# A kernel of 8 cores with a ring of weight slots: all tiles of the first feed-forward are cast into the slots and stored from there

## The edit

The list `FIRST_CASTS` goes and `DIRECT` takes in all 18 tiles of the first feed-forward. The stage `wy` goes with its six DRAM-to-DRAM casts. The tiles 2, 3, 6, 4, 5, 7 are now cast by POOL into their slots (L1766), with the waits that the other tiles of `DIRECT` have, and each gets a store on SP (L1874). Their six loads on SP go. The condition at L1865 loses its second half, since in layer 0 every tile of the image is now stored from a slot.

```diff
-FIRST_CASTS = [0, 1] + ff_tiles(0)
-DIRECT = [("f", 0, j) for j in FIRST_CASTS[:2] + FIRST_CASTS[8:]]
+DIRECT = [("f", 0, j) for j in [0, 1] + ff_tiles(0)]
...
-    for j in FIRST_CASTS[2:8]:
-        later(41.0, "wy", 0, j)
...
-                elif stage == "wy":
-                    j, = a
-                    pool.e.dma_start(out=DAP(wc_d, (5 + j) * 128 * WCOLS, [[WCOLS, 128], [512, 8], [1, 512]]), in_=wsrc(0, ("f", 0, j))
-                                     ).then_inc(*up16("wx%d" % (5 + j), 0))
...
-                    if l or not cast_in(t0):
+                    if l:
                         sp.wait_ge(*at("wx%d" % (image_of(tile) % 23), l))
                     else:
                         sp.wait_ge(*at(slot_of(t0)[0] + "s", t0))
```

## The computation

```python
z = x @ w_in                       # 1024 x 2576, split among four mixers
y = concat(y_a, y_b, y_c, y_d)     # short conv, gated linear attention, Conformer conv, gMLP
x = layer_norm(ALPHA * x + y @ w_out, ln1_g, ln1_b)
h = jnp.square(jax.nn.relu(x @ w_ff1)) @ w_ff2     # 1024 -> 4096 -> 1024
x = layer_norm(ALPHA * x + h, ln2_g, ln2_b)
```

## The kernel as it stood

| | us |
|---|---|
| runs of the kernel | 1677.9, 1682.85, 1685.72; median 1682.85 |
| the profiled execution | 1677.86 |
| its span on the slowest core, 2 | 1676.3 |
| spans of the cores 0 to 7 | 1671.9, 1664.3, 1676.3, 1659.8, 1670.1, 1663.3, 1658.5, 1672.2 |
| TensorE busy on core 2 | 1544.4 (92%) |
| VectorE, ScalarE, GpSimd busy | 859.1, 684.1, 162.9 |
| mean granted clock of TensorE, cores 0 to 7 | 0.978 to 0.983 |
| moved by DMA | 294.48 MB, queue of SP 42.4% and of POOL 26.5% of the 16 engines' span |

### Its profile

The page is one execution under the profiler, slowest core; times in us unless marked ns, Lnnn a source line. Parts: engine busy times, 40 slices in busy tenths (PEclk is TensorE's granted clock), DMA queues, the critical chain, the costliest instruction groups (busy, mean ns, idle before and its releaser), DMA issues.

```text
span 1676.3 us, 29116 instructions; the slowest of 8 cores (1658.5 to 1676.3 us)
## 1 busy us (share of the span) xinstructions
PE 1544.4 (92%) x9762; PEld 793.0 (47%) x9762; DVE 859.1 (51%) x1858; ACT 684.1 (41%) x1268; POOL 162.9 (10%) x184
## 2 busy tenths in 40 slices
PE   4877999999978999999999998999999889999996
PEld 2443544544444544445455544455545445544553
DVE  4661636653664456745365363654554654365325
ACT  3353344265323545336433353335353253344233
POOL 1210101210110111110002010010000100000000
PEclk9998999999989999999999999999999999999998
DMA  9999998876968889997989446434732563424332
GB/s 174 212 164 210 188 231 207 185 204 217 194 142 140 211 254 196 219 169 229 207 205 179 123 166 246 167 107 151 277 127 77 158 226 106 164 101 160 119 125 88
DMA packets 104113, 294.48 MB, mean 176 GB/s; under 512 B 17154, under 2 KB 67842, under 8 KB 80130
## 3 DMA queue, kind: packets, MB, share of 16 engines
q1 hardware_dynamic: 48546, 236.20, 42.4%
q0 software_dynamic: 54720, 56.14, 26.5%
q10 hardware_dynamic: 704, 0.29, 0.1%
HBM read 311.28 MB, written 68.62 MB: 227 GB/s over the span
## 4 chain that ended last, share of the span: by engine, by line
PE 71%; DMA 12%; DVE 8%; issue 5%; ACT 2%; another core or an unknown queue 1%; SPq 1%; POOL 1%; DVEq 0%; ACTq 0%; POOLq 0%
PE pst L873 40%; PE pst L1164 24%; DMA s_fr<-w_in 3%; DVE s_acc L1424 2%; PE pst L1096 2%; DMA wc<-w_ff 2%; DMA s_acc<-x 2%; DMA wc<-s_mr 1%; DMA wc<-s_fr 1%; DMA s_fr<-w_ff 1%; DMA s_fr<-wc 1%; DMA s_mr<-wc 1%; PE pst L1145 1%; SPq L1838 0%
## 5 line engine op out<-in xcount | busy, mean ns | idle before, releaser
L873 PE MATMUL pst<-s_xbF,s_fr 128*128 128x512 bf16 (+1 forms) x2560 | 510.0, 352 | 6.7 <-ACT s_sring L1383 4.7
L1164 PE MATMUL pst<-s_fr,s_hbuf 128*128 128x512 bf16 x2176 | 504.6, 382 | 3.8 <-DMA s_fr<-w_ff 1.2
L873 PEld LDWEIGHTS pst<-s_xbF,s_fr 128*128 128x128 bf16 x2560 | 230.1, 99 | 245.7 <-issue 22.8
L1383 ACT ACTIVATE s_sring<-pst 128x512 f32<-128x512 f32 x320 | 169.6, 533 | 421.0 <-PE pst L873 352.6
L1164 PEld LDWEIGHTS pst<-s_fr,s_hbuf 128*128 128x128 bf16 x2176 | 208.9, 98 | 240.3 <-issue 16.9
L873 PE MATMUL pst<-s_xbM,s_mr 128*128 128x512 bf16 (+1 forms) x1200 | 239.4, 348 | 15.2 <-DMA s_mr<-wc 7.2
L1748 DVE SCALAR_TENSOR_TENSOR s_acc<-s_acc,pst 128x512 f32<-128x512 f32 x204 | 138.4, 685 | 177.0 <-PE pst L1164 176.8
L873 PEld LDWEIGHTS pst<-s_xbM,s_mr 128*128 128x128 bf16 x1200 | 107.4, 98 | 129.0 <-issue 23.4
L1741 DVE TENSOR_TENSOR s_hbuf<-s_sring 128x512 bf16<-128x512 f32 x120 | 73.3, 611 | 163.3 <-ACT s_sring L1383 163.2
L1386 ACT ACTIVATE s_hbuf<-s_sring 128x512 bf16<-128x512 f32 x200 | 113.1, 566 | 19.0 <-ACT s_sring L1383 0.8
L1820 POOL TENSOR_TENSOR s_fst<-s_fst,s_cNH 128x1 f32<-128x1 f32 x68 | 55.4, 815 | 672.0 <-DVE s_fst L1417 672.0
(11 more groups left out here) (203 smaller groups left out, 1250.1 us busy)
## 6 DMA issues: line engine op xcount, KB each, us to landing
s_fr<-wc SPq DMA_DIRECT2D x118, 1024.0 KB, 7.3
s_mr<-wc SPq DMA_DIRECT2D x41, 1024.0 KB, 8.9
wc<-w_ff POOLq DMA_DIRECT2D x22, 1024.0 KB, 35.2
wc<-s_fr SPq DMA_DIRECT2D x15, 1024.0 KB, 9.8
s_fr<-w_ff POOLq DMA_DIRECT2D x10, 1024.0 KB, 13.8
x<-s_acc SPq DMA_DIRECT2D x17, 512.0 KB, 3.7
s_acc<-x SPq DMA_DIRECT2D x17, 512.0 KB, 8.8
s_acc<-xp SPq DMA_DIRECT2D x16, 512.0 KB, 10.0
```

The costliest lines, as they stand in the source:

```text
L873: ins = pe.e.matmul(out, lhsT, rhs, start=start and i == 0, stop=stop and i == len(pieces) - 1, **kw)
L1164: ins = pe.e.matmul(b.c(0, 512), hidden(k, q, hc, c * 128, 128), w.c(hc * 512, 512), start=hc == 0, stop=hc == 7)
L1383: act.e.activation(r.c(0, tn), bank("up", k, q, hc, t).c(0, tn), AF.Relu).then_inc(*free("up", k, q, hc, t))
```

## On the chip

Run time stayed within half a per cent, down by 0.34%.

The changed kernel takes 1676.97 us (median of 16 runs) where the one before, measured beside it, takes 1682.78: a ratio of 0.9966, with a 95% interval of 0.9951 to 0.9980. A second comparison (experiment 5) gave 0.9971, 0.9959 to 0.9983. So the change is worth about 5.7 us, 0.3%, where I had said 7.5.

The account below looks back on a forecast made before the run. It took TensorE, busy 92% of the span, plus its waits on the slowest core, core 2, as the bound. Gains of 7.2 + 2.9 + 0.4 = 10.5 us less 3.0 gave 7.5: 1682.85 to 1675.4 us, range 1668 to 1686.

Parts of the forecast that it names:

- Removed from SP: Without six reloads on SP, the store of (m,0,0) goes sooner and TensorE's wait before `ac(1,0)` goes: 7.2 us gained.
- The lead: Time from the issue of the load of (m,1,2) at the end of `g(1,1)` to its use: 18.3 us.
- the cover: Before `up(0,0,0)`, VectorE's copy of the transposed rows would hide the 1.72 us wait for (f,0,2), so no gain there.
- Clock: The two slow matmul groups after the wait at `ac(1,0)` return to usual speed: 2.9 us gained.
- The sum before the hold: On core 2, gains from the wait, the slow groups and the (f,0,4) wait, if nothing new waits: 10.5 us.
- The hold on POOL: Cast (f,0,6) waits for the store of (f,0,1), delaying `n1(0,1)` and so VectorE, ScalarE and TensorE: 3.0 us lost.
- rival B: No hold on POOL and less traffic: 10.5 us gained, 1672.4 us, down to 1668; chance 0.18.
- The supply: Feed-forward casts at 19.8 us each are in time: (f,0,4) lands at 178.7, before its use at 185.2; no cost.
- my sign for a late cast: Prediction is wrong if TensorE waits over 2 us for `s_fr<-w_ff` before 200 us.
- The maximum follows: The other slow cores lose the same kind of wait as core 2, so the slowest core's time falls too, by 7.5 us.
- the total of 7.5: Net gain forecast on core 2: 10.5 us less 3.0 us.

Follow-up runs that it names:

- experiment 5: The changed kernel run again with no further edit, timed against the kernel before: 1680.12 us against 1684.02, ratio 0.9971.
- experiment 1: Kernel before, six DRAM-to-DRAM casts kept, with SP's stores of (m,0,0) and (m,0,1) moved ahead of the load of (f,0,2): 1685.95 us, ratio 1.0011.
- experiment 11: Changed kernel, but (f,0,4), (f,0,5) and (f,0,7) still cast from DRAM to DRAM at their old place: 1696.17 us, ratio 1.0066 to the kernel before.
- experiment 2: Changed kernel, but (f,0,10) cast from DRAM to DRAM in the gap of the casts' queue: ratio 0.9958 to the kernel before.
- experiment 7: As experiment 2, but block 4's row loads bring only the first 512 of 1,024 columns: ratio 0.9958 to the kernel before.

## Afterwards

### Why the prediction came near, and what in it was wrong

**Removed from SP: right.** Both stores back to back, the load of (m,1,2) right after `g(1,1)`, 7.2 us gone. The lead is 16.4 us (123.59 to 139.99), where I had 18.3. The step was sound but not whole: in experiment 1 removing this wait alone was worth nothing, since the reload of (f,0,2) came next. I had put that wait at nothing because VectorE's copy covered its 1.7 us; the cover held only as long as the cast landed at 114 us.

**Clock: right.** The slow groups after `ac(1,0)` are gone, and the clock of 140 to 160 us is 1.00 where it was 0.74. From 120 to 140 us, where one group at 131.23 runs slow in both kernels, it is 0.83 where it was 0.91.

**The sum before the hold, 10.5 us: measured 10.3** at `dn(0,0,0,0)`.

**The hold on POOL, 3.0 us: wrong; here it costs nothing.** The term rests on the store of (f,0,1) taking 14.5 us, as before. It took 9.0, with one cast issued ahead of it instead of six, and the cast that waits for it went at 108.45. In this the kernel did what rival B says. The mechanism is real: it shows in experiment 11, at 1.4 us of VectorE's time, where the cast waited until 112.99 us for this store.

The prediction set beside this term an estimate of 4.4 us from the Trainium skill ("DMA: Bandwidth & Descriptors", "Anatomy of one DMA"). That fit is for transfers that GpSimd issues, and this store is issued by SP. It comes out at no hold, as was measured, but the store took twice the 4.4 us.

**The supply: the step that failed.** I followed the casts to (f,0,4), needed at 185, and stopped; my sign for a late cast, too, ended at 200 us. I also let the casts follow one another without a pause from 99.5, while POOL issued none between 109 and 149 us, as no slot was free. (f,0,4) was in time all the same, landing at 149.39 + 19.4 = 168.8. The late one is (f,0,10), three casts further, used at `up(0,2,0)`. When the path in front became 10 us shorter, the uses moved up by 10 us, and a cast that had its slot only at the end of the tile before could not follow: 16.3 us from issue to landing became 24.3. The price, wait and slow groups, is 10.3 - 3.0 = 7.3 us on core 2. The casts issued between 181 and 217 us took 18.9 to 24.3 us each, near the 19.8 that I had worked out; I checked one tile against it where I should have checked all.

**The maximum follows: only in part.** The last core's gate moves by 3.2 us (245.0 to 241.8), and cores 5 and 6 come later than before, at 241.4 and 236.0 instead of 236.0 and 233.9. On core 5 this is not the change: it waited 4.8 us for a tile of w_in at 21 us, and reached `n1(0,0)` at 109.58 instead of 104.07. The runs give 5.7, 3.4 to 8.2. So the total of 7.5 is near by luck: a hold of 3.0 that did not come stood in for a part of the give-back of 7.3 that did.

**What stays open.** The profiled executions explain 2.3 to 3.2 us of a timed 5.7, as that of the kernel before was a quick one; the timed spans above show the 5.5, but that the slow cores gained more because the long waits stood on them was followed in one execution only. And the kernels with the soonest gates give some of it back later. With the mean span of the timed executions, less the mean gate of the one profile, experiment 2 takes 1433.5 us from the gate to the end, the changed kernel 1430.2 and the kernel before 1431.5. Pieces are seen in the profiles, all as means of the cores: near 380 us the changed kernel waits 1.1 us more for the mixer's tile, and at 800 us 0.9 more; and in the 220 us behind block 3's gate the clock (one less the granted clock, times the stretch) costs 8.5 us in experiment 2, 6.6 in the changed kernel and 6.3 before. Their sum was not tested.

### What to carry to other kernels

When a wait is removed, move every later use up by what is gained and check each transfer of the stage against its new use, to the last one; the wait comes back at the first whose issue is tied to a slot that frees late. Issue casts in one queue in the order of their use, with filler only in a gap: one cast in a gap ended the wait at `up(0,2,0)`, though what it gained in time is inside the noise, and three ahead of the first cost 1%. And look for the second limit right behind the first: here reordering one queue alone only moved waits of 5.2 and 7.2 us to the tile before, where they were 6.8 and 12.3. Before reading a small difference from one profile, look at the cores' spread ahead of the change: here it was as large as the gain.

### What the hardware showed that I had not expected

Transfers of the same size landed at very different times, and it seems to have mattered most what stood beside them: stores of about 1 MiB took 9.0 to 20.4 us, the reload of (m,1,2) 8.7 and 13.3, and a cast of 1 MiB into a slot 13.4 us with no cast shortly ahead, 24.3 with one 16 us ahead, and 62.0 with three just ahead. Halving the bytes of four row loads (experiment 7) left VectorE's longest wait at 3.9 to 7.5 us, against 6.3 to 8.8.
